# Cross-attention on split operands, and a diagonal read from copied scores

### Which function is being tuned?

```python
# cross-attention into the normed memory (256 rows), 4 heads of 256
k, v = split_cols(rms_norm(mem, g) @ w_kv, (1024, 1024))
sc = einsum('bqhd,bkhd->bhqk', q * 256 ** -0.5, k)
p = softmax(sc, axis=-1)
o = einsum('bhqk,bkhd->bqhd', p, v)

# state-space mixer, 4 groups, 32 heads, chunks of 128, both directions
cb = einsum('bclgn,bcsgn->bcgls', Cc, Bc)
m = cb[:, :, :, None] * segsum_exp(a)       # forward and backward
y = y_f + y_b + xs * D_skip[:, None]
```

### What does the change do?

- Keys, values and queries of cross-attention are evacuated by ScalarE into fp32 buffers. GpSimd then rounds each to fp32r and subtracts, which gives a high and a low part.
- Scores and values are three fp32r products in place of one fp32 product. The probabilities are split as well, by ScalarE (high) and VectorE (low).
- The memory's norm is no longer multiplied into the keys but into the scores, in the instruction that takes the maximum, which also copies the scores out of PSUM. Its row is made at unit 15 in place of 5.
- The diagonal of C B was a product on VectorE and 16 one-column matmuls in each layer. VectorE now reads it for each group from the copied scores `cb`, with a multiply by the identity and a sum.

```diff
-    put(6, "dve", "mem_row")
+    put(16, "dve", "mem_row")
-        if kind == "mk":
-            put(FIRST_UNIT[g] + units + (2 if b == 0 else 1), "dve", "mk", g)
-        if kind in ("mv", "xq", "q", "k", "v", "xbc", "z", "gate0", "gate1", "gate2"):
+        if kind in ("mk", "mv", "xq"):
+            put(FIRST_UNIT[g] + units + 1, "pool", "xa_parts", g)
+        if kind in ("mk", "mv", "xq", "q", "k", "v", "xbc", "z", "gate0", "gate1", "gate2"):
             put(FIRST_UNIT[g] + units + late.get((kind, b), 0), "act", "evac", g)
-    put(5, "pe", "mem_row")
+    put(15, "pe", "mem_row")
         put(u + 5, "act", "xa_copy", h)
+        put(u + 5, "dve", "xa_split", h)
-    put(u + 1, "dve", "cb_prod")
-    put(u + 3, "pe", "cb_diag")
-    put(u + 4, "dve", "d_gain")
     for g in range(SG):
+        put((65, 83, 95, 113)[g], "dve", "d_gain", g)
...
                     take(lay, i % 2)
                     for t in range(NT):
-                        for k in range(2):
-                            ins = mm(S[i % 2][:, T * t:T * (t + 1)], xqT[:, 2 * i + k, P * t:P * (t + 1)],
-                                     mkT[:, 2 * i + k, :], k == 0, k == 1)
+                        o, q = S[i % 2][:, T * t:T * (t + 1)], slice(P * t, P * (t + 1))
+                        for k in (2 * i, 2 * i + 1):
+                            mm(o, xqH[:, k, q], mkH[:, k, :], k == 2 * i, False)
+                            mm(o, xqL[:, k, q], mkH[:, k, :], False, False)
+                            ins = mm(o, xqH[:, k, q], mkL[:, k, :], False, k == 2 * i + 1)
...
+                if kind == "xa_parts":
+                    name, b = GROUPS[i][:2]
...
+                    wait_evacuated(pool, lay, name, b)
...
+                    nc.gpsimd.tensor_copy(high, full)
+                    pool.drain()
+                    nc.gpsimd.tensor_tensor(low, full, high.bitcast(F32), ALU.subtract).then_inc(done, 1)
...
-                    v.tensor_reduce(mx[b][:, 0:2], v3(S[b][:, :], 2), AX.X, ALU.max)
+                    for t in range(NT):
+                        q = slice(T * t, T * (t + 1))
+                        ins = v.tensor_tensor_reduce(sc[b][:, q], mrow, S[b][:, q], 1.0, -3.0e38, ALU.mult, ALU.max,
+                                                     mx[b][:, t:t + 1])
+                    ins.then_inc(side_free[b], 1)
...
+                elif kind == "xa_split":
+                    dve.wait_ge(xa_att_h, XH * lay + i + 1)
+                    low(attL, v3(S[2][:, :], 2), attH).then_inc(side_free[2], 1)
+                    dve.drain().then_inc(xa_copied, 1)
...
                 elif kind == "d_gain":
-                    dve.wait_ge(cbdiag_done, lay + 1)
+                    dve.wait_ge(cb_ready, SG * lay + i + 1)
                     for c in range(NT):
-                        q = 2 * SH * c + SH
-                        ins = v.tensor_tensor(v3(dgain[:, SH * c:SH * (c + 1)], SG), v3(dtv[:, q:q + SH], SG),
-                                              gains(S[3][:, SG * c:SG * (c + 1)], SG, HPG), ALU.mult)
-                    ins.then_inc(side_free[3], 1)
-                    dve.drain()
-                    v.tensor_tensor(v3(dgain, NT), v3(dgain, NT), r_D.unsqueeze(1).broadcast_to([P, NT, SH]),
-                                    ALU.add).then_inc(dgain_done, 1)
+                        v.tensor_tensor_reduce(cbeye[:, P * c:P * (c + 1)], cb[i % 2][:, (T + P) * c:(T + P) * c + P], ident[:, :], 1.0,
+                                               0.0, ALU.mult, ALU.add, cbdiag[:, c:c + 1])
+                    dve.drain()
+                    for c in range(NT):
+                        q, at = 2 * SH * c + SH + HPG * i, SH * c + HPG * i
+                        ins = v.scalar_tensor_tensor(dgain[:, at:at + HPG], dtv[:, q:q + HPG], cbdiag[:, c:c + 1],
+                                                     r_D[:, HPG * i:HPG * (i + 1)], ALU.mult, ALU.add)
+                    ins.then_inc(dgain_done, 1)
```

More of the change, by code:

```diff
@@ L197, in layer_plan @@
     x = [69 + 3 * i for i in range(4 * SG)]
-    u = first("v", 1)
-    put(u + 1, "dve", "cb_prod")
-    put(u + 3, "pe", "cb_diag")
-    put(u + 4, "dve", "d_gain")
     for g in range(SG):
+        put((65, 83, 95, 113)[g], "dve", "d_gain", g)
         u = x[4 * g] + (-8, -5, -5, -6)[g]
@@ L286, in pool_splits @@
     return u % 2 == 1 and u >= 2 * RING and not mixing
-SIDE_USES = [29, 26, 30, 22]
+SIDE_USES = [29, 26, 30, 21]
 PAR_LOADS, ROW_LOADS = 6, 7
@@ L316, in build @@
         wH_t, wL_t = sb("wH", RING * UT * UC, F32R), sb("wL", RING * UT * UC, F32R)
-        regA, regB, scr = sb("regA", 6144), sb("regB", 6144), sb("scr", 6400)
+        with nc.sbuf_tensor("regA", [P, 6144], F32) as regA:
+            pass
+        regAr = sb("regAr", 6144, F32R)
+        with nc.sbuf_tensor("regB", [P, 6144], F32) as regB:
+            pass
+        regBr = sb("regBr", 6144, F32R)
+        with nc.sbuf_tensor("scr", [P, 6400], F32) as scr:
+            pass
+        scrR = sb("scrR", 6400, F32R)
         dts = sb("dts", 5 * P)
@@ L332, in build @@
         junk = sb("junk", UC, BF16)
+        cbeye = sb("cbeye", NT * P, BF16)
         def v3(ap, n):
@@ L346, in build @@
         DA_A, SSM_A, XA_A, MEM_A, MRG_A = 0, 8, 24, 24, 0
-        mkT, mvN, xqT = v3(actHf[:, T * (SSM_A + 8):T * (SSM_A + 16)], KT), v3(regA[:, 2048:4096], NT), v3(regA[:, 4096:6144], KT)
+        mkF, mkH, mkL = (v3(t[:, T * (SSM_A + 8):T * (SSM_A + 16)], KT) for t in (actLf, actH_t, actL_t))
+        xqF, xqH, xqL = (v3(t[:, T * DA_A:T * (DA_A + 8)], KT) for t in (actLf, actH_t, actL_t))
+        mvF, mvL = ([v3(t[:, 3072 + 1024 * i:4096 + 1024 * i], NT) for i in range(2)] for t in (regB, regBr))
+        mvH = [v3(regAr[:, 2048 + 1024 * i:3072 + 1024 * i], NT) for i in range(2)]
         BT, CT = v3(regA[:, 0:1024], SG), v3(regA[:, 1024:2048], SG)
@@ L366, in build @@
         attT = v3(scr[:, 2048:2560], NT)
+        attH, attL = v3(scrR[:, 2048:2560], NT), v3(scrR[:, 1536:2048], NT)
         yN = [v3(actLf[:, T * (SSM_A + 12):T * (SSM_A + 16)], HALF * NT), v3(actLf[:, T * (SSM_A + 8):T * (SSM_A + 12)], HALF * NT)]
@@ L377, in build @@
         cb = [scr[:, 2560:3072], scr[:, 3072:3584]]
-        cbprod = v3(regA[:, 4096:5120], SG)
         csT = scr[:, 4624:4752]
@@ L408, in build @@
         s4, r4 = small[:, 72:76], small[:, 76:80]
+        cbdiag = small[:, 88:90]
         xsum, xr, xss = small[:, 80:82], small[:, 82:84], small[:, 84:88]
@@ L435, in build @@
             "turned", "h", "ready", "sq", "sum", "std", "diag", "row"))
-        sp_pace, pe_pace = sem("sp_pace"), sem("pe_pace")
+        sp_pace, pe_pace, pool_pace = sem("sp_pace"), sem("pe_pace"), sem("pool_pace")
         xa_sc, xa_max, xa_exp, xa_p, xa_turned, xa_copied, xa_pv, xa_h, xa_y = (sem("xa_" + n) for n in (
@@ L439, in build @@
         bias_ready = sem("bias_ready")
+        mk_parts, mv_parts, xq_parts, xa_att_h = sem("mk_parts"), sem("mv_parts"), sem("xq_parts"), sem("xa_att_h")
         da_sc, da_max, da_exp, da_att, da_turned, da_copied, da_pv, da_sd, da_n, da_yt, da_h, da_y = (
@@ L453, in build @@
         base_ready, fwd_done = sem("dt_base"), sem("ssm_fwd")
-        prod_done, cbdiag_done, dgain_done = sem("cb_prod"), sem("cb_diag"), sem("d_gain")
+        dgain_done = sem("d_gain")
         xw_done, off_done, xsd_done, y_done, sd_done, n_done, yt_done, gh_done, ssm_y = (
@@ L639, in step @@
                             sp.wait_ge(diff_done, 16 * lay + i - len(RF) + 1)
[L640 to L643, removed]
+                        if i >= len(RB):
                             sp.wait_ge(diag_done, 16 * lay + i - len(RB) + 1)
@@ L866, in step @@
                 elif kind == "xa_scores":
-                    if i == 0:
-                        wait_evacuated(pe, lay, "xq", 1)
-                        wait_evacuated(pe, lay, "mk", 1)
+                    if i % 2 == 0:
+                        pe.wait_ge(mk_parts, 2 * lay + i // 2 + 1)
+                        pe.sem_inc(pe_pace, 1)
+                        pe.wait_ge(xq_parts, 2 * lay + i // 2 + 1)
                     take(lay, i % 2)
                     for t in range(NT):
-                        for k in range(2):
-                            ins = mm(S[i % 2][:, T * t:T * (t + 1)], xqT[:, 2 * i + k, P * t:P * (t + 1)],
-                                     mkT[:, 2 * i + k, :], k == 0, k == 1)
+                        o, q = S[i % 2][:, T * t:T * (t + 1)], slice(P * t, P * (t + 1))
[3 more added lines that the diff above has]
+                            ins = mm(o, xqH[:, k, q], mkL[:, k, :], False, k == 2 * i + 1)
                     ins.then_inc(xa_sc, 1)
@@ L886, in step @@
                     pe.wait_ge(xa_copied, XH * lay + i + 1)
+                    if i % 2 == 0:
+                        pe.sem_inc(pe_pace, 1)
+                        pe.wait_ge(mv_parts, 2 * lay + i // 2 + 1)
                     for e in range(2):
```

(42 more changed lines are left out.)

### What does the profiler show before the change?

How to read it: one execution, slowest core, us unless ns; L and a number is a source line. 1 busy time by engine, 2 the same in 40 slices (tenths; PEclk the granted TensorE clock), 3 DMA queues, 4 the chain that set the end, 5 groups by cost and what they waited for, 6 DMA issues and landing times.

```text
span 1399.1 us, 22109 instructions
## 1 busy us (share of the span) xinstructions
PE 1384.9 (99%) x8179; PEld 1217.9 (87%) x8179; DVE 924.8 (66%) x1344; ACT 881.0 (63%) x1411; POOL 351.3 (25%) x177
## 2 busy tenths in 40 slices
PE   8999999999999999999999999999999999999998
PEld 8899898888888889888899998988888888888886
DVE  5568575898988455554554775768989874555533
ACT  6566677986755456555446765779776564565543
POOL 1310010111023444444414000112010244444442
PEclk9999999999999999999999999999999999999999
DMA  8665445668655556666655555555666655565663
GB/s 271 199 175 172 130 137 163 168 197 214 197 191 182 182 177 184 194 188 218 196 182 171 168 152 149 145 170 165 201 199 204 199 173 189 169 194 182 194 196 120
DMA packets 158182, 253.85 MB, mean 181 GB/s; under 512 B 12681, under 2 KB 59899, under 8 KB 157819
## 3 DMA queue, kind: packets, MB, share of 16 engines
q1 hardware_dynamic: 157347, 250.73, 58.7%
q10 hardware_dynamic: 728, 1.71, 0.3%
HBM read 250.18 MB, written 2.23 MB: 180 GB/s over the span
## 4 chain that ended last, share of the span: by engine, by line
PE 94%; ACT 3%; DVE 1%; DMA 1%; issue 0%; DVEq 0%; ACTq 0%; SPq 0%
PE PS L676 76%; PE S L676 15%; PE S L683 1%; ACT wH L1032 1%; ACT scr L1189 1%; DVE wL L1418 1%; PE S L938 1%; PE S L1002 0%; PE S L909 0%; DMA w_raw<-in_w_mem_kv_dram 0%; ACT actLf L1063 0%; PE S L881 0%; DMA regA<-in_mem_dram 0%; ACT L1189 0%; ACT L1209 0%
## 5 line engine op out<-in xcount | busy, mean ns | idle before, releaser
L1032 ACT CAST wH<-w_raw 128x1024 fp32r<-128x1024 f32 x436 | 456.1, 1049 | 445.4 <-PE PS L676 302.9
L1418 DVE TENSOR_TENSOR wL<-w_raw,wH 128x1024 fp32r<-128x1024 f32 x326 | 416.3, 1283 | 316.1 <-ACT wH L1032 297.8
L1348 POOL TENSOR_TENSOR wL<-w_raw,wH 128x1024 fp32r<-128x1024 f32 x110 | 269.1, 2447 | 404.2 <-ACT wH L1032 404.2
L676 PE MATMUL PS<-hHL,wH 128*128 128x256 f32 (+1 forms) x2016 | 313.3, 303 | 1.0 <-ACT regA L1051 1.0
L676 PEld LDWEIGHTS PS<-hHL,wH 128*128 128x128 f32 x2016 | 266.2, 190 | 12.0 <-issue 2.6
L676 PE MATMUL PS<-wH,actH 128*128 128x512 f32 x560 | 222.5, 397 | 0.0
L676 PE MATMUL PS<-wH,actL 128*128 128x512 f32 x560 | 218.4, 390 | 0.0
L676 PE MATMUL PS<-wH,hHL 128*128 128x512 f32 x768 | 200.9, 403 | 0.0
L676 PEld LDWEIGHTS PS<-wH,hHL 128*128 128x128 f32 x768 | 139.9, 188 | 33.1 <-issue 6.5
L676 PE MATMUL PS<-hHL,wL 128*128 128x256 f32 x1152 | 167.6, 283 | 0.0
L676 PEld LDWEIGHTS PS<-hHL,wL 128*128 128x128 f32 x1152 | 156.2, 191 | 6.3
(11 more groups left out here) (256 smaller groups left out, 1551.9 us busy)
## 6 DMA issues: line engine op xcount, KB each, us to landing
w_raw<-in_w_in_dram SPq DMA_DIRECT2D x192, 512.0 KB
w_raw<-in_w_ffn_in_dram SPq DMA_DIRECT2D x176, 256.0 KB
w_raw<-in_w_branch_dram SPq DMA_DIRECT2D x64, 512.0 KB
w_raw<-in_w_ffn_out_dram SPq DMA_DIRECT2D x44, 512.0 KB
w_raw<-in_w_mem_kv_dram SPq DMA_DIRECT2D x32, 512.0 KB
regA<-cs_rows SPq DMA_DIRECT2D x64, 256.0 KB, 4.9
w_raw<-in_w_out_dram SPq DMA_DIRECT2D x16, 512.0 KB
regA<-in_mem_dram SPq DMA_DIRECT2D x4, 256.0 KB, 5.7
```

The costliest lines, as they stand in the source:

```text
L676: return nc.tensor.matmul(o, l, r, start=first, stop=last, skip_group_check=True)
L1032: nc.scalar.copy(wH[:, slot], raw[:, slot]).then_inc(h_done[slot], 1)
L1348: nc.gpsimd.tensor_tensor(wL[:, slot], raw[:, slot], wH[:, slot].bitcast(F32), ALU.subtract).then_inc(l_done[slot], 1)
L1418: v.tensor_tensor(wL[:, slot], raw[:, slot], wH[:, slot].bitcast(F32), ALU.subtract).then_inc(l_done[slot], 1)
```

### How fast was the old version?

| | |
|---|---|
| median of three runs | 1400.9 us (1400.49 to 1402.95) |
| span of the profiled execution | 1399.1 us |
| TensorE busy, matmuls | 1384.9 us, 99% |
| TensorE weight loads | 1217.9 us, 87% |
| VectorE busy | 924.8 us, 66% |
| ScalarE busy | 881.0 us, 63% |
| GpSimd busy | 351.3 us, 25% |
| share of TensorE in the chain that ended last | 94% |
| granted TensorE clock, windows of 0 to 1000 us | 1.00 |

### What was expected?

It took TensorE, almost wholly its matmuls, to bound the kernel: 4.6 (cross-attention) + 1.0 (diagonal) + 2.0 (memory row) = 7.6 us off 1400.9, so 1393.3 us, 8 in 10 within 1389.5 to 1398.5.

### What happened to the run time?

The edit cost 0.55% of the run time.

| | before | after |
|---|---|---|
| median | 1400.75 us (six runs) | 1408.34 us (six runs, 1405.2 to 1411.46) |
| ratio of the times | | 1.0055, 95% interval 1.0045 to 1.0065 |
| span of the profiled execution | 1399.1 us | 1403.4 us |
| TensorE busy | 1384.9 us | 1380.1 us |
| TensorE's waits, all rows of its list | 8.0 us | 17.0 us |

The kernel became slower by 0.55%. The profiled execution after is the fastest of its six: its mean granted clock was 0.997. The other five have 0.992 to 0.994 and take 1407.93 to 1411.46 us.

The account below looks back on a forecast made before the run.

Parts of the forecast that it names:

- the twelve new copies and subtractions on GpSimd: Cross-attention's new GpSimd work: perhaps 5 us for each of 12 groups, fitting between GpSimd's splits, so no wait expected.
- The strongest way to slower: Memory projections: GpSimd's pairs delay weight splits queued behind them, some 1.5 us at 8 groups, 12 us, ending at 1405 us.
- Cross-attention on split operands: Scores and values: a head-step falls from 1.73 to 1.44 us; over 4 heads, 2 steps, 2 layers this saves 4.6 us.
- The diagonal without its matmuls: Attention in both layers: removing the matmuls mostly lengthens TensorE's waits; 1.0 us comes back, against 3.7 if all counted.
- The memory row made ten units later: At the start: TensorE's single 2.1 us wait for the memory norm's diagonal goes, as it is long ready; saves 2.0 us.

### Why was the prediction wrong?

It forecast 1393.3 us, 0.5% faster; measured was 1408.3 us, 0.55% slower, outside its range.

**The step that failed: the twelve new copies and subtractions on GpSimd, "so I expect no wait".** It judged GpSimd by its own idle time and by when its results are needed. It did not ask what VectorE can do meanwhile. While GpSimd ran one of its 2.4 us subtractions, VectorE's weight splits and small sums with two SBUF inputs, and its small fp32 copies inside SBUF, stood still. From 26 to 48 us VectorE was busy 19.87 us of 22 after the change, and 13.63 with these pairs of a copy and a subtraction left out. **This is the main cause: with the twelve GpSimd pairs left out the kernel took 1394.8 us, and with them 1408.3.** (Without them the output lacks the low parts; the number of matmuls and all other steps stayed.) VectorE's statistics for the norm then came late and made TensorE wait 4.8 us, and its cumulative sums 2.0 us in each layer. The size of the work was not the mistake: a pair was put at perhaps 5 us, and GpSimd's busy time grew by 53.3 us for twelve, 4.4 each, its own holds included.

The trace of the kernel before already showed the effect (VectorE, then GpSimd):

```profile
37.67 2.36 DVE L1438 COPY lp<-par 128x120 f32<-128x120 f32 x1
```

```profile
37.55 2.40 POOL L1348 TENSOR_TENSOR wL<-w_raw,wH 128x1024 fp32r<-128x1024 f32 x1 [4.22 <-ACT wH L1032]
```

VectorE's small copy inside SBUF took 2.36 us and ended with GpSimd's subtraction; the same copy took 0.22 us in the kernel after, where it was not held. The Trainium skill ("SBUF — State Buffer", section "Who interferes with whom") says that VectorE in a two-port mode, which a copy can enter, contends with GpSimd, and that whoever issues first gets the shared port pair for the whole instruction while the other blocks fully. The two rows agree.

**The strongest way to slower was half right.** It let the pairs delay the weight splits that GpSimd does itself, and came to 1405 us. TensorE never waited for a GpSimd split directly, and the 4.8 us wait came from held VectorE instructions. But the wait at the cumulative sums has this delay in its chain, in both layers: pair, late split, late weight load, ScalarE waiting 2.55 us for it, and VectorE last. Its 12 us, 1.5 at each of eight projection groups, is a sum that no run shows: the delay reached TensorE at two places, not at eight. With the pairs moved to later units, held VectorE instructions stood in that chain in both layers without a late split or load, and the wait was 2.9 us in a layer: they can make it alone. How the 2.0 us of the change divide between the two paths, no run separates.

**Missing from the sum: the half clock.** After some waits of about 2 us and more, TensorE's granted clock fell to 0.50 for some microseconds; behind the 4.8 us wait this cost 3.0 us, in the profiled execution. It did not follow every such wait. The other four waits of about 2 us in that execution had none, and with the pairs in quarters, with waits of 4.4 and 4.1 us in four pauses, the mean clock stayed at 0.999. With the memory row back at its old place it followed both waits at the cumulative sums. What decides it stays open.

**Cross-attention on split operands, 4.6 us: right.** 12 single-pass products took 1.44 us against 1.73 for the fp32 ones.

**The diagonal without its matmuls, 1.0 us: nearly right, but for the clock.** Most of what the removed matmuls freed turned into waiting at the attention transposes, as forecast: 4.1 us for two layers against 1.4 before, 2.7 more. The matmuls had held TensorE for 1.70 us in a layer from their start to the next one's, not the 1.84 that their row shows with its overlap, so 3.4 - 2.7 = 0.7 us came back. But one pause of 2.06 us now stands where there had been two short ones. In the run without the pairs it was followed by a stretch at half clock in one layer, where 16 matmuls took 3.50 us in place of 2.16; that costs more than the 0.7.

**The memory row made ten units later, 2.0 us: kept only without the pairs.** The 2.1 us wait at the row is gone, but with the pairs TensorE then reached the first norm transpose earlier and waited there. With the row put back alone the wait of 4.8 split into 2.8 at the row and 2.1 at the transpose, and the kernel took 1409.5 us. Without the pairs the wait at the norm transpose did not appear, so there the gain was kept.

All terms but the pairs come close to the forecast: 1394.8 us were measured without the pairs, against 1401.3 for the kernel before beside it, so 6.4 us of the 7.6 forecast.

Not settled: a placement of the whole pairs that costs nothing. Moved to later units they took 1407.0 us, behind the cumulative sums 1412.1, and cut in quarters, at their old place, 1401.4, which is level with the kernel before. A version that gives the pairs to ScalarE was not tried.

### What carries over to other kernels?

Before giving an idle GpSimd work on SBUF, price it on VectorE: add GpSimd's instruction time to those VectorE chains that fall beside it, and find which of them TensorE waits for. Then look at what stands behind the new work in GpSimd's own queue, as a late weight split there delayed the next load. Where GpSimd must do it, short instructions bound what one VectorE instruction can lose (0.5 us against 2.2 here), though not what a chain of them loses. And when TensorE is nearly always busy, a new pause of 2 to 5 us can cost a good part of its length again in half clock (3.0 us behind one of 4.8, 1.3 or more behind one of 2.06).

### What did the runs show of the hardware?

- A VectorE sum of 128x2 elements took 0.16 us alone, 0.69 beside GpSimd subtractions of 128x256, and 2.35 beside one of 128x1024; a copy out of PSUM beside a GpSimd cast took its usual 0.41.
- GpSimd is held as well: its two weight subtractions at 31.99 us took 6.74 us together, where most others took 2.4 each.
- In the six executions of the kernel after, time and mean granted clock go together: 1405.2 us at 0.997, 1407.9 to 1408.4 at 0.994, and 1411.3 and 1411.5 at 0.992.
- The half clock did not follow pauses of one length alike: in the profiled execution of the kernel after, four waits of about 2 us had none behind them, and with the memory row put back two waits of the same length at the cumulative sums were followed by 0.66, and by 0.81 and 0.85, in slices of 5 us.
